# Transposed residual stream, matmul norms and folded pooling weights in a two-layer encoder trunk

## What was changed

- `x`, the residual scratch and `out` are stored channel-major, in tiles of 2 x 128 channels x 512 tokens (512 KB, as before); the output projection now produces that layout, by swapping its two operands. The host reorders input and output.
- The front has no transposes. ScalarE squares a tile, a matmul with a matrix of ones sums the squares over the channels, and gives the sum on all partitions, for 4 tiles together. The final norm works in the same way.
- Gate, scale and shift are per-partition columns. The output stage is one VectorE instruction for each 512 tokens instead of two. The modulation is computed in columns, with the weights as the stationary operand and 2 moving columns.
- Only the 8 blocks of `ada_w` for shift and scale of layer 0 are computed ahead of the first projection. The 4 for its gate come in the pooling of sequence 0, the 12 of layer 1 in the pooling of sequence 1.
- `pool_w` is multiplied into the pooling part of `even_in_w` once (64 matmuls, "fold"), and the matmul with `pool_w` in each round is gone. The window sum is one scan, all on VectorE.
- Front buffers are 8 instead of 6; the residual tiles are loaded 3 ahead instead of 2, and are 8 buffers instead of 4 in the last output stage of a sequence.
- Weights are stored by the host so that a block is contiguous on each partition (8 KB instead of rows of 1 KB).

```diff
 # modulation: before, transposed and broadcast by further matmuls; now in columns
-                        mm = e.matmul(pb[0:NSEQ, half * 256:(half + 1) * 256], self.scT[:, kc, :],
-                                      self.wring[slot][:, kc, 0:256], start=(kc == 0), stop=(kc == 7))
+                mm = e.matmul(pb[:, o:o + NSEQ], self.wring[slot][:, kc, cc * 128:(cc + 1) * 128], self.scT[:, kc, :],
+                              start=(kc == 0), stop=(kc == 7))
...
 # front, TensorE
-        for c in range(8):
-            mm = e.transpose(self.banks[first + c // 4][:, (c % 4) * 128:(c % 4 + 1) * 128],
-                             self.xf[F][i % NF][:, c * 128:(c + 1) * 128], self.ident_f[:, :])
+        for ci in range(2):
+            mm = e.matmul(pb[:, :], self.ones_b[:, :], self.fsq[i % 2][:, ci * 512:(ci + 1) * 512],
+                          start=(i % 4 == 0 and ci == 0), stop=(i % 4 == 3 and ci == 1))
...
 # front, ScalarE and GpSimd
-        e.activation(self.junk_f[:], self.xf[F][k], AF.Square, scale=1.0 / 32, accum_out=ss).then_inc(s.a_st, 1)
+        e.activation(self.fsq[i % 2], self.front_tile(F, i), AF.Square).then_inc(s.a_fq, 1)
...
-        e.tensor_scalar(xf, xf, self.frstd[:, k:k + 1], 1.0, op0=ALU.mult, op1=ALU.mult).then_inc(s.q_sc, 1)
+        e.tensor_tensor(xf, xf, r2, op=ALU.mult).then_inc(s.q_sc, 1)
...
 # TensorE, start of the program (sequence 0, layer 0)
-        e.wait_ge(s.d_abT, 8)
-        e.wait_ge(s.d_ada, 12)
+        for n in range(6, 8):
+            self.pe_ada(e, 0, n)
+        e.wait_ge(s.pwl, 16)
+        for kb in range(8):
+            self.pe_fold(e, 0, kb)
+        for i in range(4, 8):
+            self.pe_norm(e, 0, i)
...
 # pooling on TensorE
-            S3(k)    # 4 matmuls with pool_w
+            if b == 0 and tg == 2:
+                e.wait_ge(s.a_f, min(8 * g + 8 + 2 * tg, 32))
+                self.pe_ada(e, 0, 8 + g)
+            if b == 0 and g + 1 < 4:
+                self.pe_fold(e, g + 1, 2 * tg)
+            if b == 1 and tg < 3:
+                self.pe_ada(e, 1, 3 * g + tg)
...
 # pooling on VectorE
-                    e.tensor_tensor(t1[1][:, 0:528], a[:, 16:544], a[:, 15:543], op=ALU.add).then_inc(s.d_win, 1)
+                e.tensor_tensor_scan(win, a[:, 32:544], a[:, 32 - w:544 - w], init, op0=ALU.add, op1=ALU.subtract
+                                     ).then_inc(s.d_win, 1)
...
 # output stage
-                    mm = e.matmul(self.banks[obanks[n % nb]][:, :], self.yT[:, j, i * 128:(i + 1) * 128],
-                                  self.ow[:, j, dh * 512:(dh + 1) * 512], start=(j == 0), stop=(j == 7))
+                    mm = e.matmul(self.banks[obanks[n % nb]][:, :], self.ow[:, j, c * 128:(c + 1) * 128],
+                                  self.yT[:, j, tg * 512:(tg + 1) * 512], start=(j == 0), stop=(j == 7))
...
-                e.tensor_tensor(tt[:], self.banks[obanks[(2 * m + dh) % len(obanks)]][:, :],
-                                Gb[:, dh * 512:(dh + 1) * 512], op=ALU.mult).then_inc(s.d_om, 1)
-                e.tensor_tensor(xv, tt[:], xv, op=ALU.add).then_inc(s.d_oa, 1)
+                e.scalar_tensor_tensor(xv, self.banks[obanks[(2 * m + ci) % len(obanks)]][:, :],
+                                       self.abT[l][:, 16 + c, b:b + 1], xv, op0=ALU.mult, op1=ALU.add).then_inc(s.d_om, 1)
...
 # order of the transfers, output stages
-        for m in range(NT):
-            if m + 2 < NT:
-                load(m + 2)
-            if F is not None and m + NF < NT:
-                self.sp_front(e, F, m + NF)
+        for m in range(3):
+            self.sp_load(e, l, b, h, m)
+        for m in range(NT):
+            e.wait_ge(s.d_om, 32 * O + 2 * m + 2)
+            e.dma_start(out=self.xs[b][OUT_ORDER[l, h][m]], in_=self.xtile(O, m)).then_inc(sem, 16)
+            if m + 3 < NT:
+                self.sp_load(e, l, b, h, m + 3)
+            if F is not None and m >= 1 and m + 7 < NT:
+                self.sp_front(e, F, m + 7)
```

More of the change, by code:

```diff
@@ L23 @@
 RING = 6
-ARENA_BYTES = 64 * 1024
+EVEN_BLOCKS = EVEN_IN // 256
+FIN_AT = {4 * tg + 5 + u: (4 * tg + 2 * u, 4 * tg + 2 * u + 1) for tg in range(4) for u in range(2)}
+PLAIN = {0: 0, 1: 1, 2: 2, 3: 3, 4: 4, 6: 5}
+ARENA_BYTES = 75 * 1024
 ORD = tuple(range(15, -1, -1))
@@ L314, in n_front, with loaded, stored @@
-    def n_front(self, F, i):
-        return 16 * (F * len(range(i % NF, NT, NF)) + i // NF + 1)
+                add(("sqk", b, hh), d["odd_in_w"][12 + hh], free)
+                add(("svg", b, hh), d["odd_in_w"][20 + hh], free)
+    def loaded(self, O, m):
+        if O in PLAIN:
+            return self.s.xl[m % 4], 16 * (4 * PLAIN[O] + m // 4 + 1)
+        return self.s.xlf[m % XTF], 16 * (1 + NT // XTF * (O // 2 - 2) + m // XTF + 1)
+    def stored(self, O, m):
+        if O in PLAIN:
+            return self.s.xst[m % 4], 16 * (4 * PLAIN[O] + m // 4 + 1)
+        return self.s.xstf[m % XTF], 16 * (NT // XTF * (O // 2 - 2) + m // XTF + 1)
@@ L332, in sp_program @@
+        for i in range(4, NT):
+            if i == 4:
+                e.wait_ge(s.p_ada, 4)
+            elif i == 8:
+                e.wait_ge(s.p_ada, 6)
+            self.sp_front(e, 0, i)
+        e.dma_start(out=self.gw, in_=d["gla_gate_w"]).then_inc(s.gwl, 16)
+        e.dma_start(out=self.gb4, in_=d["gla_gate_b"]).then_inc(s.gbl, 16)
+        e.dma_start(out=self.wTf, in_=d["sgu_wT"].rearrange("p (a b) -> p a b", a=8)).then_inc(s.wTl, 16)
         sbv = d["sgu_b"]
@@ L343, in sp_program @@
                 self.sp_out(e, l, b, 0)
-                self.sp_out(e, l, b, 1)
-        for k in range(4):
-            e.wait_ge(s.xst[k], self.n_tile(7, 12 + k))
+                if l == 0:
+                    self.sp_out(e, l, b, 1)
+                else:
+                    self.sp_last(e, b)
+        for k in range(XTF):
+            sem, n = self.stored(7, NT - XTF + k)
+            e.wait_ge(sem, n)
     def sp_front(self, e, F, i):
@@ L394, in sp_out @@
                 self.sp_front(e, F, i)
-        load(0)
-        load(1)
+        for m in range(4):
+            self.sp_load(e, 1, b, 1, m)
         if F is not None:
@@ L588, in pool_gla @@
         s = self.s
-        e.wait_ge(s.p_tr, NT * (3 + b))
+        e.wait_ge(s.d_ev, NT * (3 + b))
+        e.wait_ge(s.a_hT, NT * (3 + b))
+        if b == 1:
+            for k in range(4, XTF):
+                e.wait_ge(*self.stored(5, NT - XTF + k))
         e.memset(self.rmask, 1.0).then_inc(s.q_rm, 1)
@@ L637, in pool_sb @@
         e.wait_ge(s.p_o, 32 * (4 + 2 * b) + 25)
-        for k in range(2, 4):
-            e.wait_ge(s.xst[k], self.n_tile(4 + 2 * b, 12 + k))
         for P in self.P:
@@ new lines, in pe_ada, with fold_home @@
+    def pe_ada(self, e, l, n):
+        s, pb = self.s, self.banks[7]
+        _, slot, need, _ = self.W[self.at["ada", l, n]]
+        e.wait_ge(s.wr[slot], need)
+        for cc in range(2):
+            o = NSEQ * (2 * n + cc)
+            for kc in range(8):
+                mm = e.matmul(pb[:, o:o + NSEQ], self.wring[slot][:, kc, cc * 128:(cc + 1) * 128], self.scT[:, kc, :],
+                              start=(kc == 0), stop=(kc == 7))
+        mm.then_inc(s.p_ada, 1)
+    def fold_home(self, g, kb):
+        pb = self.banks[2 + kb // 2] if g == 0 else self.banks[7]
+        o = 256 * (kb % 2) if g == 0 else 256
+        return pb[:, o:o + 256]
@@ new lines, in pe_fold @@
+    def pe_fold(self, e, g, kb):
+        s = self.s
+        _, slot, need, _ = self.W[self.at["wa", g]]
+        e.wait_ge(s.wr[slot], need)
+        wa = self.wring[slot][:, :, :].rearrange("p a b -> p (a b)")
+        if g > 0:
+            e.wait_ge(s.a_f, 8 * g + kb)
+        for cb in range(2):
+            o = cb * 1024 + kb * 128
+            mm = e.matmul(self.fold_home(g, kb), wa[:, o:o + 128], self.poolw[:, g, cb, :], start=(cb == 0), stop=(cb == 1))
+        mm.then_inc(s.p_f, 1)
+    def pe_program(self, e):
+        s, banks = self.s, self.banks
+        e.wait_ge(s.a_sc, 1)
+        for n in range(6):
+            self.pe_ada(e, 0, n)
+        e.wait_ge(s.q_odd, 2)
+        for i in range(4):
+            self.pe_norm(e, 0, i)
+        for n in range(6, 8):
+            self.pe_ada(e, 0, n)
+        e.wait_ge(s.pwl, 16)
+        for kb in range(8):
+            self.pe_fold(e, 0, kb)
+        for i in range(4, 8):
+            self.pe_norm(e, 0, i)
@@ L1247, in act_program @@
             self.act_half2(e, b)
[L1248 to L1253 removed]
+            self.act_out(e, 0, b)
         for b in range(NSEQ):
@@ new lines, in act_fold, with act_out @@
+    def act_fold(self, e, g, kb):
+        s = self.s
+        e.wait_ge(s.p_f, (kb | 1) + 1 if g == 0 else 8 * g + kb + 1)
+        e.activation(self.Wp[:, kb, g * 256:(g + 1) * 256], self.fold_home(g, kb), AF.Copy).then_inc(s.a_f, 1)
+    def act_out(self, e, l, b):
+        F = self.next_front(l, b, 1)
+        if F is not None:
+            for i in range(FAHEAD):
+                self.act_sq(e, F, i)
```

(101 more changed lines are left out.)

962 lines of the change are left out of this document (456 added, 506 removed).

## What the kernel has to compute

```python
D_MODEL = 1024; BATCH = 16; SEQ = 2048; POOL_WINDOWS = (2, 4, 8, 16); POOL_GROUP = 256

def rmsnorm(x, g):
    xf = x.astype(jnp.float32)
    y = xf * lax.rsqrt(jnp.mean(xf * xf, axis=-1, keepdims=True) + EPS)
    return (y * g.astype(jnp.float32)).astype(x.dtype)

def ada_modulate(x, c, norm_g, ada_w, ada_b):
    ada = jax.nn.silu(c) @ ada_w + ada_b            # ada_w: 1024 x 3072, one c for each sequence
    shift, scale, gate = jnp.split(ada, 3, axis=-1)
    h = rmsnorm(x, norm_g) * (1.0 + scale[:, None, :]) + shift[:, None, :]
    return h, gate[:, None, :]

def pool_mixer(a, pool_w, pool_scale):
    # for each of 4 groups of 256 channels: causal mean over w tokens, less the token itself
        outs.append(win_sum / count[None, :, None] - af[..., sl])
    p = jnp.stack(outs, axis=2).astype(a.dtype)
    y = jnp.einsum('bsgc,gcd->bsgd', p, pool_w).reshape(B_, S, POOL_WIDTH)
    return y * pool_scale

def even_layer(...):
    h, gate_res = ada_modulate(x, c, norm_g, ada_w, ada_b)
    a, u, v, gate = _split(h @ in_w, EVEN_SIZES)    # 5120 columns
    ya = pool_mixer(a, pool_w, pool_scale)
    yb = spatial_gating(u, v, sgu_norm_g, sgu_w, sgu_b)
    y = jnp.concatenate([ya, yb], axis=-1) * jax.nn.silu(gate)
    return x + gate_res * (y @ out_w)               # out_w: 2048 x 1024
# odd_layer: the same frame round a gated linear attention and a stick-breaking attention
# reference: even_layer, odd_layer, then rmsnorm(x, final_g)
```

## The kernel as it stood

| | before |
|---|---|
| time, median of 2 runs | 2936.93 us (2935.64 to 2938.22) |
| the profiled execution's time | 2935.3 us |
| span of its slowest core (core 3) | 2933.8 us |
| spans of the 8 cores | 2911.5 to 2933.8 us |
| busy: TensorE, VectorE, ScalarE, GpSimd | 2599.0, 1695.1, 1465.4, 1147.2 us |
| chain that ended last, by engine | PE 62%, DMA 12%, DVE 9%, ACT 8%, issue 7%, POOL 2% |
| mean granted TensorE clock | 0.957 |

### One profiled run, no edit

The page is one execution under the profiler, slowest core; times in us unless marked ns, Lnnn a source line. Parts: engine busy times, 40 slices in busy tenths (PEclk is TensorE's granted clock), DMA queues, the critical chain, the costliest instruction groups (busy, mean ns, idle before and its releaser), DMA issues.

```text
span 2933.8 us, 61583 instructions; the slowest of 8 cores (2911.5 to 2933.8 us)
## 1 busy us (share of the span) xinstructions
PE 2599.0 (89%) x18256; PEld 1505.0 (51%) x18256; DVE 1695.1 (58%) x2097; ACT 1465.4 (50%) x3135; POOL 1147.2 (39%) x1010
## 2 busy tenths in 40 slices
PE   4688999889899979998999999987999889999987
PEld 2443474444356434554455665543565446556653
DVE  0346662365664164555577766767455566677768
ACT  1522041443113154665177777776566157777773
POOL 2334103313301331433076666651243146676660
PEclk8699999989999999999999999999999999999999
DMA  9941933374382284311731113056250623211106
GB/s 169 184 66 15 243 99 47 98 227 64 53 263 44 29 216 129 52 23 24 214 45 16 16 16 31 23 135 207 48 73 2 175 63 45 29 17 16 16 11 221
DMA packets 224979, 254.19 MB, mean 87 GB/s; under 512 B 91144, under 2 KB 175112, under 8 KB 224670
## 3 DMA queue, kind: packets, MB, share of 16 engines
q0 software_dynamic: 176928, 80.26, 22.5%
q1 hardware_dynamic: 47744, 170.00, 17.3%
HBM read 263.37 MB, written 67.11 MB: 113 GB/s over the span
## 4 chain that ended last, share of the span: by engine, by line
PE 62%; DMA 12%; DVE 9%; ACT 8%; issue 7%; POOL 2%; SPq 0%; ACTq 0%; DVEq 0%; POOLq 0%
PE bank L760 17%; PE bank L1134 10%; PE bank L912 5%; PE bank L1120 4%; PE bank L970 4%; PE bank L1151 4%; PE bank L1181 4%; PE bank L831 4%; PE bank L1166 3%; DMA arena<-x 3%; DVE arena L1810 2%; DMA wr<-ada_w 2%; DMA arena<-xs_scratch 2%; DMA xs_scratch<-arena 1%; DVE tt L1691 1%
## 5 line engine op out<-in xcount | busy, mean ns | idle before, releaser
L1810 DVE TENSOR_TENSOR_SCAN arena<-arena,bank 128x2048 f32<-128x2048 f32 (+15 forms) x256 | 614.4, 2413 | 265.5 <-ACT arena L1471 265.4
L760 PE MATMUL bank<-hT,wr 128*128 128x512 bf16 x3072 | 698.8, 385 | 10.5 <-DMA arena<-pool_w 7.6
L760 PEld LDWEIGHTS bank<-hT,wr 128*128 128x128 bf16 x3072 | 302.9, 99 | 371.0 <-issue 32.7
L912 PE MATMUL bank<-ow,yT 128*128 128x512 bf16 x2048 | 467.7, 387 | 17.4 <-DVE tt L1691 17.3
L659 POOL TENSOR_TENSOR xt<-arena 128x1536 bf16<-128x1536 f32 (+15 forms) x171 | 341.9, 2001 | 221.6 <-PE bank L1166 117.1
L1134 PE MATMUL bank<-hT,wr 128*128 128x512 bf16 x1536 | 390.1, 379 | 31.8 <-ACT tt L1508 22.7
L1471 ACT ACTIVATE arena<-bank 128x512 f32<-128x512 f32 (+3 forms) x640 | 346.3, 543 | 105.5 <-PE bank L1151 83.3
L912 PEld LDWEIGHTS bank<-ow,yT 128*128 128x128 bf16 x2048 | 202.2, 100 | 265.1 <-issue 49.4
L1151 PE MATMUL bank<-arena 128*128 128x512 bf16 (+3 forms) x640 | 226.7, 356 | 27.6 <-ACT arena L1471 12.2
L1480 ACT ACTIVATE junk<-bank 128x512 bf16<-128x512 f32 (+3 forms) x426 | 230.4, 547 | 26.9 <-PE bank L1166 25.1
L1134 PEld LDWEIGHTS bank<-hT,wr 128*128 128x128 bf16 x1536 | 132.9, 97 | 162.1 <-issue 53.7
(11 more groups left out here) (165 smaller groups left out, 3992.8 us busy)
## 6 DMA issues: line engine op xcount, KB each, us to landing
arena<-xs_scratch SPq DMA_DIRECT2D x80, 512.0 KB, 5.8
arena<-x SPq DMA_DIRECT2D x48, 512.0 KB, 7.8
xs_scratch<-xt SPq DMA_DIRECT2D x48, 512.0 KB, 6.1
xs_scratch<-arena SPq DMA_DIRECT2D x48, 512.0 KB, 5.7
xt<-xs_scratch SPq DMA_DIRECT2D x48, 512.0 KB, 5.6
wr<-even_in_w POOLq DMA_DIRECT2D x40, 512.0 KB, 7.6
wr<-odd_in_w POOLq DMA_DIRECT2D x80, 256.0 KB, 5.8
wr<-ada_w POOLq DMA_DIRECT2D x24, 512.0 KB, 18.5
```

The source lines that it names most:

```text
L760: mm = e.matmul(pb[:, :], w[:, kc, :], self.hT[:, kc, tg * 512:(tg + 1) * 512], start=(kc == 0), stop=(kc == 7))
L912: mm = e.matmul(self.banks[obanks[n % nb]][:, :], self.yT[:, j, i * 128:(i + 1) * 128], self.ow[:, j, dh * 512:(dh + 1) * 512], start=(j = ...
L1810: e.tensor_tensor_scan(row, row, bass.AP(one.tensor, one.offset, [[512, 128], [0, L]]), 1.0, op0=ALU.mult, op1=ALU.mult).then_inc(s.d_P, 1)
```

## Expected

The prediction took TensorE to bound the kernel over most of its span, with the change acting elsewhere. Its terms, 88 + 18 + 61 + 4 = 171 us less, gave 2766 us, with a range of 2710 to 2840 us.

## Timing with the edit

Change in run time: -4.0%.

The kernel became faster. The ratio of its time to that of the kernel before is 0.9604 (95% interval 0.9552 to 0.9656). The profiled execution took 2811.03 us, against 2935.3 us before.

The account below looks back on a forecast made before the run.

Parts of the forecast that it names:

- the first projection at 70 us: Prologue: fewer modulation blocks, about 8 of 24, and contiguous loads bring the first projection from 158.81 to 70 us, 88 less.
- The output stages with a front, even layer: Output stages that also normalise the next tiles: transposes and half of VectorE's work leave, saving 28 and 15 us.
- The 290 GB/s used as the limit: Output stage with a front: DMA queues are full at 290 GB/s, so the stage takes 70 us.
- the pooling of sequence 0 at 135 us: Pooling: projections need about 111 us; pool_w matmuls and gaps go, modulation and fold come in; 144 to 135 us, 9 less.
- The pooling of sequence 1: Second sequence's pooling: the same 135 us and 9 us less, 18 us for both sequences.
- the counter-case: Scans limit pooling (9 us a round, 60 more), prologue gains only 40, three-stream stages nothing: about 2957 us; no separate chance.
- The output stage behind the attention of sequence 0: Output stage with a front after that attention: 18 us less, by estimate.
- Small terms: Stages that only carry the residual: tied to store and load, 4 us less in all.

## Looking back

### Why the prediction was right in direction and too large in size

- **The cause of the gain.** Loads ahead of the first projection set the start of the work. With 8 of 24 modulation blocks there instead of all, the first projection came at 61.1 instead of 158.8 us. With all 24 blocks put back ahead of it, and nothing else undone, the kernel took 2862.28 instead of 2811.03 us, with the first projection at 132 us. That deferral is the main cause of the measured outcome, 51 us of about 124; how the other 73 divide is read from the stages, and apart from the weight layout no run undid another part of the change. The forecast had the first projection at 70 us, 88 less, and 97.7 were measured, so this term was right and a little small. Its ground, loads of about 25 us each, is one piece of the chain of waits: loads are in flight together, and the profile before has a median of 18.5 us from issue to landing.
- **The output stages with a front, even layer.** The claim was that transposes and half of VectorE's work leave them, 28 and 15 us. The forecast counted the first from a GpSimd row at 548.55 us, but its first output matmul came at 555.22. Measured, with the gating before them: 31.6 and 19.0 us; from the first to the last output matmul 92.9 to 67.2 and 85.1 to 72.8. The outcome fits the claim, but no run put the transposes or the second VectorE instruction back, and deeper buffers for front and residual came in the same change, so which of them brought it is not shown. The 290 GB/s used as the limit was none: the stage after moved 330 GB/s.
- **The step that failed: the pooling of sequence 0 at 135 us, 9 less than before.** It took 181.2 us, 46 more than that and 37 more than before, as much as the whole shortfall (171 - 124.5 us); the other misses cancel out. The step took the 111 us of projections and let modulation and folds in without a price of their own, left out the front of 8 tiles that stands in the first two rounds, and asked what the engines must do, not in which order each meets it. With the fold weights issued by GpSimd behind 4 front tiles instead of behind 8 and 16, the same bytes and instructions otherwise, the stage took 158 us, and the ratio to the kernel before fell from 0.9604 (0.9552 to 0.9656) to 0.9506 (0.9491 to 0.9521). With the front's instructions inside its first two rounds cut to 8 columns on top of that, it took 149 us. The other 28 us above the 121 us of the same pooling for sequence 1 were not taken apart by a run. The trace puts 24 of them in the same two rounds, as waits between engines, table loads of ScalarE (1.28 us each, two a round), TensorE at a lower clock behind a wait (16 matmuls in 5.30 instead of 3.62 us) and folds. A round with folds took 8.5 us and one of the same stage without 6.9, about 19 us over the 12 rounds with folds, an estimate; sequence 1 has no folds, but modulation in as many rounds. The Trainium skill, "ScalarE: Activation LUTs", section "What ACT_TABLE_LOAD costs", gives about 1283 ns for such a load, and the trace agrees. For a whole switch of tables it gives about 2.66 us with a drain; here the next activation began 1.3 us after the start of the load, with the engine busy until 0.02 us ahead of it, so the measured 1.3 us hold.
- **The pooling of sequence 1** was forecast at 135 us too and took 121.2. The 16 small matmuls of a modulation block took 0.54 us, and the scan of 512 columns 1.28 us, so VectorE was no limit there; the counter-case, the scans holding each round to 9 us, did not come about. Its sum was wrong too: 16 rounds of 9 us are 144 us, what the pooling took before, so it would have cost nothing against the kernel before, not 60 us.
- **The output stage behind the attention of sequence 0** was to give 18 us; attention and stage together took 8.4 us more, a second miss of 26 us. The estimate gave it the gain of the even layer's stages. From the first to the last output matmul that gain is there, 77.7 instead of 92.7 us. But the first one now comes 23.8 us after the attention instead of 8.5, because TensorE first needs the norms of four front tiles, and the loads of all tiles start only when the attention ends and frees their buffers. With front tile 3 loaded first it came 18 us earlier, and the time did not move: the transfers were full (share 1.02) and the next front tile was then missing. Behind the stage 8.1 us pass instead of 1.5 until the next matmul, with the final norm's last matmuls in between; that is read from the trace and was not tried.
- **Small terms.** The four output stages that carry only the residual were to give 4 us. From the first to the last output matmul they take 60, 58, 60 and 61 us before and 55, 61, 66 and 65 after, 9 us more in all. In the first linear attention's one the chain alternates between stores and the store queue, where a load for three tiles ahead waits for a store; that this is the cause is argued, not tried. The contiguous weight layout, which the forecast put into the prologue, brought 23 us there (first projection at 84 us in rows) and lost most of it later: 2816.29 against 2811.03 us in all, which the spread of the executions does not tell apart.

### What to carry to other kernels

A load is only as early as its place in the program of the engine that issues it: before counting bytes, walk the issuing engine's program and see what each load stands behind. Work put into the first rounds of a pipelined stage is priced by the chain through all engines, in their program order, not by each engine's busy time. Where two queues competed here, larger packets took bandwidth from the other queue, so pack what is urgent and not what may wait.

### What the runs showed of the hardware

- With the same total over the first 60 us (12.65 and 12.84 MB), the weight queue moved 5.77 MB in rows of 8 KB in DRAM and 4.40 MB in rows of 1 KB, against the same competing stream of tiles in 4 KB rows. I had expected the total to fall, from about 220 to about 175 GB/s; it was 211 and 214.
- With the front of the first rounds cut to 8 columns, TensorE was idle for 2.4 to 3.7 us ahead of each of the first three, and then 16 matmuls of 512 columns took 5.30 us where the next 16 took 3.62. The granted clock was 0.67 over the first 16, a mix of the two levels of 1.2 and 2.4 GHz, and 1.00 over the next. In the changed kernel it was 0.76 to 0.82 from 60 to 120 us and 1.00 from 165 to 214 us.
- A piece of the chain of waits is no measure of a stall. The 38.06 us of `wr<-ada_w` at 553 us look like the largest loss, but TensorE was busy for 33.6 us of it, and its own list of waits there is short:

```profile
PE bank L726 <- DMA wr<-ada_w: 4.4, 2, 3.8
```
